# Seven block products in place of eight for gate and up, with half-unit splits and a reordered opening

## The chip, the cores and the metric

One Trainium2 chip, all 8 of its cores. Every core runs the same program on its own data, and the time is the device time of the slowest core, in microseconds (us). Engines are TensorE (PE, with its weight loads as PEld), VectorE (DVE), ScalarE (ACT), GpSimd (POOL) and the DMA queues; most transfers are issued by SyncE (SP).

## The reference, cut to what matters

```
h = concat([meta, x])                      # 16 + 512 tokens, 1024 features
for layer in range(2):
    h = h + 0.5 * swiglu(rms_norm(h, g_ffn1[layer]), w_ffn1_in[layer], w_ffn1_out[layer])
    u = rms_norm(h, g_mix[layer])
    h = h + (attn_mixer(u) if layer == 0 else pool_mixer(u))
    h = h + 0.5 * swiglu(rms_norm(h, g_ffn2[layer]), w_ffn2_in[layer], w_ffn2_out[layer])
return rms_norm(h, g_final)[:, 16:]

def swiglu(h, w_in, w_out):                # w_in: 1024 x 5632, w_out: 2816 x 1024
    u = h @ w_in
    return (silu(u[..., :2816]) * u[..., 2816:]) @ w_out
```

Everything is float32. The change is in the first `swiglu` of layer 0, the only FFN that each core computes for all 528 tokens (the attention needs keys and values of all of them). After the attention a core goes on with its own 64 tokens and 16 before them.

## The kernel before

**Precision by splitting.** A float32 operand becomes two float32r parts, high and low, and each product is three matmuls: high by high, low by high, high by low. ScalarE writes the high part (`w_hi`, a Copy), VectorE subtracts it from the source for the low part (`w_lo`).

**Units.** The weights come as a stream of 300 units of 128 x 1024 floats (512 KB), each by one DMA into a slot. There are 13 slots of `raw` from the start (`RAW`), 8 more (`more_raw`) once the values of the attention are made, and 9 more (`kv_raw`) as keys and values are used up. A slot is fetched again when its unit has been split (SP waits on `lo_ready`). The split units lie in a ring of four places (`RING`), `w_hi` and `w_lo`: unit i can be split when the product of unit i-4 is done.

**The first FFN.** Features lie on partitions, tokens on the free axis. 22 hidden tiles of 128 in three blocks of 8, 8 and 6 (`BLOCKS`). A hidden tile takes two units, one of gate and one of up: per unit 8 steps over the 1024 inputs, 3 matmuls of parts and 2 token halves of 264 columns, so 48 matmuls (`in_step`, L404). VectorE scales both results by `rinv` (L1103), ScalarE applies Silu, VectorE multiplies (L1112) and makes `hid_lo` (L1114) beside ScalarE's `hid_hi` (L858). After each block come 8 output units (L459): 384 matmuls in a block of 8 tiles, 288 in the last, and h is added up (L1120). The normalisation by column (`rinv`) is not applied to x but to the results, so the products start as soon as the first x tile and the first unit are split; the sums of squares, the root and the reciprocal run beside them.

**Order.** All orders are written out by hand; `before_result_of(u)` puts ahead of the work on unit u's result all splits whose ring place comes free before it. After this stage come keys, queries, values and the attention, then two more FFNs of the same splitting but with few tokens (L654, L678), the pooling, and the last FFN, whose weights are used unsplit (L759, L780).

Of the kernel before, what the change touches and what calls it, by code (L numbers as in the profile page):

```python
# [25 lines left out]
P = 128  # L26
# [14 lines left out]
NH = 8  # L41
# [8 lines left out]
RAW = 13  # L50
# [9 lines left out]
BLOCK_F = [sum(BLOCKS[:b]) for b in range(len(BLOCKS))]  # L60
K_AT = BLOCK_AT[-1]
# [21 lines left out]
RANK = {u: i for i, u in enumerate(SPLIT)}  # L83


def last_free(u):

    return max(v for i, v in enumerate(SPLIT) if i < RING or SPLIT[i - RING] < u)
# [4 lines left out]
FIRST_UNITS = (0, 2, 5)  # L93
# [6 lines left out]
C_IDENT, C_ONES, C_MASK, C_BAND, C_SEL = 0, P, 2 * P, 2 * P + 2 * Q, 2 * P + 2 * Q + BANDS  # L100
# [24 lines left out]
_free += [(V_AT + DK - 1 + RING, RAW + s) for s in range(MORE)]  # L125
_free += [(split_when(KV_LAST[j]), RAW + MORE + j) for j in range(KV)]
# [14 lines left out]
def trunk(nc, xT, weights, w_fg, b_fg, pad, gains_d, pool_scale, g_final, consts_d, out):  # L141
    ctx = ExitStack()
    with ctx:
# [11 lines left out]
        consts = sb("consts", [P, C_COLS])  # L155
        gains = sb("gains", [P, 6, DK])
# [60 lines left out]
        first.close()  # L217
        attn = ExitStack()
# [12 lines left out]

        gained = ExitStack()
# [3 lines left out]
        more_raw = sb("more_raw", [P, MORE, UNIT])  # L236

        ident = consts[:, C_IDENT:C_IDENT + P]
        ones = consts[:, C_ONES:C_ONES + P]
# [5 lines left out]
        landed = [sem(f"landed{i}") for i in range(RAW + MORE + KV)]  # L245
# [12 lines left out]
        sums_done, root_ready, rinv_ready = sem("sums_done"), sem("root_ready"), sem("rinv_ready")  # L258
        drained = sem("drained")
# [38 lines left out]
        def raw_of(u):  # L298
            at = SLOT[u]
            if at < RAW:  # L300
                return raw[:, at, :]
            return more_raw[:, at - RAW, :] if at < RAW + MORE else kv_raw[:, at - RAW - MORE, :]
# [7 lines left out]
        def pair(i):  # L310
            return psum[i][:, :, 0:HALF]

# [24 lines left out]
        def first_units():  # L337

            for b, nf in enumerate(BLOCKS):
                for l in range(nf):  # L340
                    yield b, l, BLOCK_AT[b] + 2 * l
# [8 lines left out]
        def _(sp):  # L350
            def fetch(u):

                if LAST[u] is not None:
                    sp.wait_ge(*((lo_ready, RANK[LAST[u]] + 1) if LAST[u] in RANK else (unit_done, LAST[u] + 1)))
                elif RAW <= SLOT[u] < RAW + MORE:
                    sp.wait_ge(unit_done, V_AT + DK)
                elif SLOT[u] >= RAW + MORE:
                    sp.wait_ge(pv_done, KV_LAST[SLOT[u] - RAW - MORE] + 1)
                n = unit_cols(u)
                sp.dma_start(raw_of(u)[:, 0:n], weights[u, :, 0:n]).then_inc(landed[SLOT[u]], 16)  # L360

            sp.dma_start(gains[:, :, :], gains_d).then_inc(gains_landed, 16)
            for k in range(DK):
                sp.dma_start(h[:, k, :], xT[:, k, :]).then_inc(x_landed[k], 16)
                if k in FIRST_UNITS:
                    fetch(FIRST_UNITS.index(k))
            sp.dma_start(consts[:, :], consts_d).then_inc(consts_landed, 16)
            for u in range(len(FIRST_UNITS), UNITS):
                fetch(u)
            for e in range(2):  # L370
# [5 lines left out]
        def _(pool):  # L376
            nc.gpsimd.memset(eps_col[:, :], EPS).then_inc(set_up, 1)
# [12 lines left out]
        def _(pe):  # L390
            def column_sums(at):

                for e in range(2):
                    mm = nc.tensor.matmul(psum[at][:, e, 0:HALF], ones, sumsq[:, e * HALF:(e + 1) * HALF],
                                          start=True, stop=True)
                mm.then_inc(sums_done, 1)

            def in_step(u, at, k):

                whi, wlo = w_hi[:, RANK[u] % RING, :], w_lo[:, RANK[u] % RING, :]  # L400
# [16 lines left out]
            def first_products():  # L417

                for k in range(DK + BEHIND):
                    if k < DK:  # L420
# [3 lines left out]
                        in_step(0, 0, k)  # L424
                    if k >= BEHIND:
                        if k == BEHIND:
                            pe.wait_ge(lo_ready, 2)
                        in_step(1, 1, k - BEHIND)


            for b, nf in enumerate(BLOCKS):
                for l in range(nf):
                    if b == l == 0:
                        first_products()
                        continue
                    for u in (BLOCK_AT[b] + 2 * l, BLOCK_AT[b] + 2 * l + 1):
                        pe.wait_ge(lo_ready, RANK[u] + 1)
                        if u >= 4:
                            pe.wait_ge(drained, u - 3)
                        if u == 3:  # L440
                            pe.wait_ge(root_ready, 1)
                        for k in range(DK):
                            in_step(u, u % 4, k)
                            if u == 2 and k == DK // 2:
                                pe.wait_ge(consts_landed, 16)
                                pe.wait_ge(square_added, DK)
                                column_sums(3)
                for m in range(DK):
                    u = BLOCK_AT[b] + 2 * nf + m
                    pe.wait_ge(lo_ready, RANK[u] + 1)  # L450
                    pe.wait_ge(drained, u - 3)
                    whi, wlo = w_hi[:, RANK[u] % RING, :], w_lo[:, RANK[u] % RING, :]
                    for l in range(nf):
# [3 lines left out]
                        for w, a in ((whi, hid_hi), (whi, hid_lo), (wlo, hid_hi)):  # L457
                            for e in range(2):
                                mm = nc.tensor.matmul(psum[u % 4][:, e, 0:HALF], w[:, blk],  # L459
# [6 lines left out]
            for i in range(DK):  # L466
                pe.wait_ge(lo_ready, RANK[K_AT + i] + 1)
                pe.wait_ge(drained, K_AT + max(i - 1, 0))
# [23 lines left out]
            for k in range(DK):  # L492
                u = Q_AT + k
                pe.wait_ge(lo_ready, RANK[u] + 1)
                whi, wlo = w_hi[:, RANK[u] % RING, :], w_lo[:, RANK[u] % RING, :]
# [7 lines left out]
            def values(i):  # L503

                u = V_AT + i
                pe.wait_ge(lo_ready, RANK[u] + 1)
                if i == 0:
                    pe.wait_ge(drained, V_AT - DK)
# [9 lines left out]
            def turn_values(i):  # L518
                pe.wait_ge(drained, V_AT - DK + i + 1)
# [68 lines left out]
            def project(m):  # L588

                u = O_AT + m  # L590
                if m < O_SPLIT:
                    pe.wait_ge(lo_ready, RANK[u] + 1)
                    whi, wlo = w_hi[:, RANK[u] % RING, :], w_lo[:, RANK[u] % RING, :]
# [45 lines left out]
            def chunk_in(s, j, i):  # L639
                u0, _, n, _ = FFNS[s]  # L640
                u, c = in_unit(u0, j, i), s * NCH + j
                pe.wait_ge(lo_ready, RANK[u] + 1)
# [5 lines left out]
                whi, wlo = w_hi[:, RANK[u] % RING, :], w_lo[:, RANK[u] % RING, :]  # L648
# [19 lines left out]
            def chunk_out(s, j, t):  # L668
                u0, _, n, _ = FFNS[s]
                u, c = out_unit(u0, j, t), s * NCH + j  # L670
                pe.wait_ge(lo_ready, RANK[u] + 1)
                pe.wait_ge(ph_ready, c + 1)
                begin, end = j == 0 and t == 0, j == NCH - 1 and t == 1
                whi, wlo = w_hi[:, RANK[u] % RING, :], w_lo[:, RANK[u] % RING, :]
# [128 lines left out]
        def _(act):  # L803
            split = [0]

            def high_through(u):

                while split[0] < len(SPLIT) and SPLIT[split[0]] <= u:
                    i = split[0]
                    v, n = SPLIT[i], unit_cols(SPLIT[i])  # L810
                    act.wait_ge(landed[SLOT[v]], 16 * (TAKEN[v] + 1))
                    if i >= RING:
                        act.wait_ge(unit_done, SPLIT[i - RING] + 1)
                    nc.scalar.activation(w_hi[:, i % RING, 0:n], raw_of(v)[:, 0:n], ACT.Copy).then_inc(hi_ready, 1)  # L814
                    split[0] += 1

            def before_result_of(u):

                high_through(last_free(u))
# [5 lines left out]
            def squares(stage, k):  # L825
                n = stage * DK + k
                if n >= 2:
                    act.wait_ge(square_added, n - 1)
# [6 lines left out]

            nc.scalar.preload_act_table_set("sqrt_and_others")
            act.wait_ge(gains_landed, 16)
# [643 lines left out]
```

## Time and profile before

| | us |
|---|---|
| median of 3 runs | 865.18 (865.07 to 867.75) |
| the profiled execution, its own time | 861.02 |
| its span on the slowest core, core 1 | 859.2 |
| spans of the 8 cores | 854.9 to 859.2 |
| TensorE busy on core 1 | 816.3 |
| VectorE busy | 470.4 |
| ScalarE busy | 360.0 |

The profile is one execution on its slowest core. A matmul's busy time overlaps its neighbours', so TensorE's pace is read from starts and from the chain, not from mean durations. The chain is followed back from the last instruction; its pieces, added up, give the span.

### The profile page before, as it was taken

What the parts mean: (1) busy time and instruction counts of PE and PEld (TensorE: products, weight loads), DVE (VectorE), ACT (ScalarE), POOL (GpSimd) and SP (SyncE); (2) the same over time, 40 slices, a digit from 0 to 9 for tenths busy, and PEclk for the clock granted to TensorE, in tenths of its full rate; (3) what the DMA queues carried; (4) which work ended last, traced back from release to release, by engine and by line L of the source; (5) the groups of instructions that cost most, each with busy time, mean ns of one, the idle gap of its engine ahead of it and who ended that gap; (6) DMA issues with size and microseconds to landing.
All of it is one profiled execution on the core that took longest, in us unless ns stands there. A gap on an engine that the chain in (4) does not pass through costs nothing.

```text
span 859.2 us, 13386 instructions; the slowest of 8 cores (854.9 to 859.2 us)
## 1 busy us (share of the span) xinstructions
PE 816.3 (95%) x5669; PEld 672.5 (78%) x5669; DVE 470.4 (55%) x571; ACT 360.0 (42%) x495; POOL 4.1 (0%) x12
## 2 busy tenths in 40 slices
PE   5999999999999999999999999999999999999765
PEld 4999999999999999999998888756665666642111
DVE  4754442344443344466536666759998999930001
ACT  5532221222221122244325444568888988821001
POOL 0000000000000000000000000000000000000000
PEclk9999999999999999999999999999999999999998
DMA  8943233233233213234136233699999999999995
GB/s 262 331 135 89 84 98 99 74 98 96 77 99 92 73 58 98 80 119 121 52 98 197 74 99 103 184 335 330 333 334 327 322 330 337 328 340 322 342 323 194
DMA packets 45306, 160.90 MB, mean 187 GB/s; under 512 B 5288, under 2 KB 5544, under 8 KB 45248
## 3 DMA queue, kind: packets, MB, share of 16 engines
q1 hardware_dynamic: 44800, 159.35, 58.0%
q8 instruction: 45, 0.74, 0.4%
q0 software_dynamic: 288, 0.57, 0.3%
q14 instruction: 13, 0.11, 0.0%
q10 hardware_dynamic: 160, 0.13, 0.0%
HBM read 159.77 MB, written 0.26 MB: 186 GB/s over the span
## 4 chain that ended last, share of the span: by engine, by line
PE 85%; DMA 10%; DVE 3%; ACT 1%; issue 1%; SPq 0%; DVEq 0%
PE pair L404 41%; PE pair L459 15%; PE pair L654 14%; PE pair L678 7%; DMA kv_raw<-weights 4%; DMA raw<-weights 3%; DMA more_raw<-weights 2%; PE pair L603 2%; PE pair L498 1%; PE pair L549 1%; PE pair L759 1%; PE pair L579 1%; PE pair L479 1%; PE pair L555 1%; DVE stats L1204 1%
## 5 line engine op out<-in xcount | busy, mean ns | idle before, releaser
L1054 DVE TENSOR_TENSOR w_lo<-raw,w_hi 128x1024 fp32r<-128x1024 f32 (+1 forms) x154 | 185.8, 1210 | 64.7 <-ACT w_hi L814 61.9
L404 PE MATMUL pair<-x_hi,w_hi 128*128 128x264 f32 x960 | 199.9, 289 | 14.7 <-DVE w_lo L1054 10.2
L814 ACT ACTIVATE w_hi<-raw 128x1024 fp32r<-128x1024 f32 (+1 forms) x154 | 160.5, 1043 | 105.4 <-PE pair L459 72.4
L404 PE MATMUL pair<-x_lo,w_hi 128*128 128x264 f32 x960 | 196.8, 287 | 0.0
L404 PE MATMUL pair<-x_hi,w_lo 128*128 128x264 f32 x960 | 195.8, 285 | 0.0
L404 PEld LDWEIGHTS pair<-x_hi,w_hi 128*128 128x128 f32 x960 | 150.3, 191 | 17.2 <-DVE w_lo L1054 11.6
L404 PEld LDWEIGHTS pair<-x_lo,w_hi 128*128 128x128 f32 x960 | 151.0, 190 | 0.0
L404 PEld LDWEIGHTS pair<-x_hi,w_lo 128*128 128x128 f32 x960 | 151.0, 191 | 0.0
L459 PE MATMUL pair<-hid_hi,w_hi 128*128 128x264 f32 x352 | 71.7, 285 | 0.0
L459 PE MATMUL pair<-hid_lo,w_hi 128*128 128x264 f32 x352 | 71.5, 285 | 0.0
L459 PE MATMUL pair<-hid_hi,w_lo 128*128 128x264 f32 x352 | 71.1, 283 | 0.0
L858 ACT ACTIVATE hid_hi<-hid_s 128x528 fp32r<-128x528 f32 x22 | 14.2, 646 | 103.7 <-DVE hid_s L1112 103.7
L654 PE MATMUL pair<-w_hi,px_hi 128*80 128x512 f32 x176 | 55.8, 398 | 1.7 <-DVE w_lo L1054 0.6
L459 PEld LDWEIGHTS pair<-hid_hi,w_lo 128*128 128x128 f32 x352 | 54.7, 189 | 0.0
L654 PE MATMUL pair<-w_lo,px_hi 128*80 128x512 f32 x176 | 54.7, 392 | 0.0
L459 PEld LDWEIGHTS pair<-hid_lo,w_hi 128*128 128x128 f32 x352 | 54.6, 188 | 0.0
L654 PE MATMUL pair<-w_hi,px_lo 128*80 128x512 f32 x176 | 54.4, 390 | 0.0
L459 PEld LDWEIGHTS pair<-hid_hi,w_hi 128*128 128x128 f32 x352 | 54.4, 189 | 0.0
L1054 DVE TENSOR_TENSOR w_lo<-kv_raw,w_hi 128x1024 fp32r<-128x1024 f32 x41 | 49.8, 1223 | 7.1 <-ACT w_hi L814 5.8
L1120 DVE SCALAR_TENSOR_TENSOR h<-pair,h 128x528 f32<-128x528 f32 x24 | 17.0, 708 | 53.9 <-PE pair L459 53.5
L855 ACT ACTIVATE silu_s<-gate_s 128x528 f32<-128x528 f32 x22 | 14.2, 647 | 75.3 <-DVE gate_s L1103 75.3
L814 ACT ACTIVATE w_hi<-kv_raw 128x1024 fp32r<-128x1024 f32 x41 | 43.3, 1057 | 2.2 <-PE pair L678 2.1
(176 smaller groups left out, 850.1 us busy)
## 6 DMA issues: line engine op xcount, KB each, us to landing
raw<-weights SPq DMA_DIRECT2D x178, 512.0 KB, 11.1
kv_raw<-weights SPq DMA_DIRECT2D x59, 512.0 KB, 18.8
more_raw<-weights SPq DMA_DIRECT2D x55, 512.0 KB, 18.5
raw<-weights SPq DMA_DIRECT2D x8, 384.0 KB, 3.5
h<-xT SPq DMA_DIRECT2D x8, 264.0 KB, 9.5
consts<-constants SPq DMA_DIRECT2D x1, 752.0 KB, 11.2
scale_row<-pool_scale POOLq DMA_DIRECT2D x2, 128.0 KB, 7.1
final_row<-g_final POOLq DMA_DIRECT2D x2, 128.0 KB, 8.7
```

The source lines that it names most:

```text
L404: mm = nc.tensor.matmul(psum[at][:, e, 0:HALF], w[:, blk], a[:, k, e * HALF:(e + 1) * HALF], start=(k == 0 and w is whi and a is x_hi), st ...
L459: mm = nc.tensor.matmul(psum[u % 4][:, e, 0:HALF], w[:, blk], a[:, l, e * HALF:(e + 1) * HALF], start=(l == 0 and w is whi and a is hid_hi ...
L479: mm = nc.tensor.matmul(psum[3][0:NH, e, 0:HALF], w[:, at], a[:, k, e * HALF:(e + 1) * HALF], start=(k == 0 and w is wf_hi and a is x_hi), ...
L498: mm = nc.tensor.matmul(psum[2][0:Q, e, :], a[:, k, 0:Q], w[:, e * 512:(e + 1) * 512], start=(k == 0 and a is x_hi and w is whi), stop=(k ...
L603: mm = nc.tensor.matmul(psum[0][0:Q, e, :], a, w[:, at], start=m == i == 0, stop=m == DK - 1)
L654: mm = nc.tensor.matmul(psum[1][0:n, c % 2, :], a[:, k, 0:n], w[:, at], start=(k == 0 and a is px_hi and w is whi), stop=(k == DK - 1 and ...
L678: mm = nc.tensor.matmul(psum[0][0:n, e, :], a[:, c % 2, t, 0:n], w[:, at], start=(begin and a is ph_hi and w is whi), stop=(end and w is wlo))
L814: nc.scalar.activation(w_hi[:, i % RING, 0:n], raw_of(v)[:, 0:n], ACT.Copy).then_inc(hi_ready, 1)
L855: nc.scalar.activation(silu_s[:, :], gate_s[:, :], ACT.Silu).then_inc(silu_ready, 1)
L858: nc.scalar.activation(hid_hi[:, l, :], hid_s[:, :], ACT.Copy).then_inc(hid_hi_ready, 1)
L1054: nc.vector.tensor_tensor(w_lo[:, i % RING, 0:n], raw_of(v)[:, 0:n], w_hi[:, i % RING, 0:n], ALU.subtract).then_inc(lo_ready, 1)
L1120: nc.vector.scalar_tensor_tensor(two(h[:, m, :]), pair(u % 4), 0.5, two(h[:, m, :]), ALU.mult, ALU.add)\
```

## The change

For 20 of the 22 hidden tiles gate and up are computed as one 2 x 2 block product with seven products in place of eight. The rows of blocks are gate and up, the inner index the two halves of the 1024 inputs, the columns the two token halves. A product is 512 inputs by 264 tokens: 4 steps by 3 matmuls, 12 in all, so 84 for a tile where there were 96. VectorE forms four combinations of weight halves for each tile, in place in the raw slots, and four combinations of x once. Partial results are carried between the five PSUM banks of a tile by three ScalarE copies and one to SBUF, and by two VectorE additions.

```
 def group(b, l, g):                                    # TensorE
     for j in range(PRODUCTS):
         step = STEP[u, j]
         pe.wait_ge(lo_ready, step + 1)
         ...  # j == 2 waits copied 4g+1, j == 4 copied 4g+3, j == 6 copied 4g+4
         to = bank(n, (A_, Z_, B_, A_, B_, C_, D_)[j])
         for k in range(DK // 2):
             for i, (w, a) in enumerate(((whi, xs_hi), (whi, xs_lo), (wlo, xs_hi))):
                 mm = nc.tensor.matmul(to, w[:, blk], a[:, j, k, :], start=j < 2 and k == i == 0, ...)

 def combine_weights(u, j):                             # VectorE, after the split of product j
     if j == 0:
         nc.vector.tensor_tensor(a11, a11, a21, ALU.subtract).then_inc(w_combined, 1)
         dve.wait_ge(w_combined, 4 * g + 1)
         nc.vector.tensor_tensor(a21, a21, a22, ALU.add).then_inc(w_combined, 1)
     elif j == 1:
         nc.vector.tensor_tensor(a21, a22, a11, ALU.subtract).then_inc(w_combined, 1)
     else:                                              # j == 3
         nc.vector.tensor_tensor(a12, a12, a21, ALU.subtract).then_inc(w_combined, 1)

 def group(b, l, g):                                    # VectorE
     before_result_of(u, 0)
     hidden_rest(f - 1)                                 # hid_lo, 528 columns
     before_result_of(u, 4)
     up_s[:, HALF:T] = bank(n, B_) + gate_s[:, 0:HALF]  # after product 4
     before_result_of(u, 5)
     gate_s[:, HALF:T] = bank(n, C_) + gate_s[:, 0:HALF]    # after product 5
     before_result_of(u, 6)
     hid_s[:, HALF:T] = up_s[:, HALF:T] * silu_s[:, HALF:T]
     hid_s[:, 0:HALF] = bank(n, D_) * silu_s[:, 0:HALF]     # after product 6

 def group(b, l, g):                                    # ScalarE
     before_result_of(u, 0);  bank(n, B_) = bank(n, A_)     # after product 0
     hidden(f - 1);           gate_s[:, 0:HALF] = bank(n, Z_)
     before_result_of(u, 1);  bank(n, C_) = bank(n, B_)     # after product 2
     before_result_of(u, 2); before_result_of(u, 3)
     silu_s[:, 0:HALF] = Silu(bank(n, A_))                  # after product 3
     before_result_of(u, 4);  bank(n, D_) = bank(n, B_)     # after product 4
     before_result_of(u, 5); before_result_of(u, 6)
     silu_s[:, HALF:T] = Silu(gate_s[:, HALF:T])
```

(The last two are written short: an assignment stands for one instruction with its waits.) The ring of splits now turns by half units: eight half places, a split of 512 columns for each product, so `before_result_of(u, j)` in a tile does the splits of the next tile, each as soon as the product eight places back is done.

The opening is rewritten. x must be normalised before it is combined, so squares, sums, root and reciprocal come first, then `normed` (VectorE) and splits of x, two tiles in the old manner (`plain_products`, 192 matmuls), and the combinations of x:

```
 nc.vector.memset(gate_s[:, 0:512], 1.0).then_inc(warm_ready, 1)
 for k in range(DK):
     add_squares(0, k)
 low_steps(1)
 column_rinv(0)
 normed(0)
 for k in range(DK):
     if k + 1 < DK:
         normed(k + 1)
     normed_low(k)
     if k in (1, 3, 5):
         low_steps(2 + k // 2)
 combine_x(1); combine_x(4); combine_x(2)
 combined_low(1); combined_low(2)
 plain_hidden(0); hidden_rest(0)
 before_result_of(2)
 combine_x(6); combined_low(4); combined_low(6)
 before_result_of(3)
 plain_hidden(1)
```

TensorE runs 9 float32 matmuls of 512 columns ahead of the column sums and 6 behind them, of ones by ones, whose result is not used (`keep_warm`). SP issues all eight x tiles ahead of the first unit, the constants come after unit 4, and `ones` is set by GpSimd. The combinations of x take room from the slots: `raw` has 7, and 6 more (`freed_raw`) open when the last gate and up product is done, so there are 13 again from there on.

## Rows read from the trace of the kernel before

**Rows 1.** The page, busy time, share and instructions of each engine.
```profile
PE 816.3 (95%) x5669; PEld 672.5 (78%) x5669; DVE 470.4 (55%) x571; ACT 360.0 (42%) x495; POOL 4.1 (0%) x12
```

**Rows 2.** The chain in order of time: start us, us, what.
```profile
15.03 14.84 PE pair L404 x108
29.86 0.89 PE pair L394 x4
30.75 78.09 PE pair L404 x642
108.84 46.73 PE pair L459 x384
155.57 93.42 PE pair L404 x768
249.00 46.73 PE pair L459 x384
295.73 70.06 PE pair L404 x576
365.79 34.90 PE pair L459 x288
...
775.49 19.37 DMA raw<-weights
```

**Rows 3.** Windows: stretch, us, PE, PEld, DVE, ACT, POOL busy, PEclk, DMA share, GB/s.
```profile
10.00:12.00 2.00, 2.00 (x11) 2.00 (x11) 0.89 (x2) 0.74 (x1) 0.00 (x0) 1.00 0.86 290
...
18.00:20.00 2.00, 2.00 (x18) 2.00 (x17) 1.85 (x3) 2.00 (x5) 0.00 (x0) 1.00 1.02 329
...
155.00:249.00 94.00, 94.00 (x775) 94.00 (x774) 40.86 (x46) 24.98 (x31) 0.00 (x0) 1.00 0.30 88
...
482.00:551.00 69.00, 65.52 (x610) 57.27 (x608) 45.69 (x81) 33.20 (x75) 0.00 (x0) 1.00 0.33 97
...
568.00:657.00 89.00, 88.36 (x401) 57.44 (x402) 80.73 (x87) 74.66 (x92) 0.00 (x0) 1.00 0.99 333
```

**Rows 4.** Groups by form, VectorE: busy us, mean ns, idle before.
```profile
L1054 DVE TENSOR_TENSOR w_lo<-raw,w_hi 128x1024 fp32r<-128x1024 f32 x146 | 178.2, 1224 | 60.9 <-ACT w_hi L814 58.0
...
L1112 DVE TENSOR_TENSOR hid_s<-up_s,silu_s 128x528 f32<-128x528 f32 x22 | 15.6, 709 | 2.7 <-DVE up_s L1103 0.5
...
L1314 DVE TENSOR_TENSOR x_pool<-pair,gains 128x256 f32<-128x256 f32 x2 | 0.8, 425 | 1.7 <-PE pair L711 1.7
```

**Rows 5.** Groups by form, ScalarE.
```profile
L814 ACT ACTIVATE w_hi<-raw 128x1024 fp32r<-128x1024 f32 x146 | 153.9, 1055 | 105.4 <-PE pair L459 72.4 <-PE pair L404 19.4 <-PE pair L654 6.2
L855 ACT ACTIVATE silu_s<-gate_s 128x528 f32<-128x528 f32 x22 | 14.2, 647 | 75.3 <-DVE gate_s L1103 75.3
```

**Rows 6.** Timeline, VectorE: start us, us, what, count.
```profile
14.88 2.26 DVE L1069 SCALAR_TENSOR_TENSOR x_lo<-h,gains,x_hi 128x528 fp32r<-128x528 f32 x3
...
25.55 3.14 DVE L1079 TENSOR_TENSOR sumsq<-sumsq,square 128x528 f32<-128x528 f32 x4
28.73 2.36 DVE L1054 TENSOR_TENSOR w_lo<-raw,w_hi 128x1024 fp32r<-128x1024 f32 x2
31.60 3.45 DVE L1084 RECIPROCAL rinv<-square 128x528 f32<-128x528 f32 x1 [0.52 <-ACT square L833]
...
488.10 1.25 DVE L1194 TENSOR_TENSOR_SCAN cum<-consts,e_buf 80x528 f32<-80x528 f32 x1
489.39 0.70 DVE L1196 TENSOR_TENSOR e_buf<-pair,cum 80x528 f32<-80x528 f32 x1
```

**Rows 7.** Timeline, ScalarE: the split of the third unit in the opening.
```profile
17.06 1.06 ACT L814 ACTIVATE w_hi<-raw 128x1024 fp32r<-128x1024 f32 x1 [0.72 <-DMA raw<-weights]
```

**Rows 8.** DMA view of 0 to 60 us: rate in 40 slices of 1.5 us.
```profile
GB/s 0 80 203 293 242 253 231 314 334 337 342 350 330 332 352 333 370 282 299 352 341 352 355 300 341 339 325 360 229 265 180 35 281 33 169 180 11 90 251 8
```

**Rows 9.** Timeline, a hand-over from ScalarE to VectorE.
```profile
110.44 0.65 ACT L858 ACTIVATE hid_hi<-hid_s 128x528 fp32r<-128x528 f32 x1 [5.06 <-DVE hid_s L1112]
...
111.11 0.71 DVE L1114 TENSOR_TENSOR hid_lo<-hid_s,hid_hi 128x528 fp32r<-128x528 f32 x1 [0.71 <-ACT hid_hi L858]
```

More of the change, by code:

```diff
@@ L427, in first_products @@
                             pe.wait_ge(lo_ready, 2)
[L428 to L447 removed]
+                        plain_step(1, 1, k - BEHIND)
@@ L448, in _ @@
+            pe.wait_ge(set_up, 1)
+            pe.wait_ge(warm_ready, 1)
+            keep_warm(WARM[0])
+            pe.wait_ge(square_added, DK)
+            column_sums(3)
+            keep_warm(WARM[1])
+            plain_products()
+            g = 0
+            for b, nf in enumerate(BLOCKS):
+                for l in range(PLAIN if b == 0 else 0, nf):
+                    group(b, l, g)
+                    g += 1
                 for m in range(DK):
                     u = BLOCK_AT[b] + 2 * nf + m
-                    pe.wait_ge(lo_ready, RANK[u] + 1)
@@ new lines, in combined_high, with plain_silu, hidden @@
+            def combined_high(j):
+                act.wait_ge(x_combined, {1: 1, 2: 3, 4: 3, 6: 4}[j])
+                nc.scalar.activation(xs_hi[:, j, :, :], combination(j), ACT.Copy).then_inc(x_combined_hi, 1)
+            def plain_silu(f):
+                act.wait_ge(unit_done, 2 * f + 1)
+                if f > 0:
+                    act.wait_ge(hid_made, 2 * f)
+                nc.scalar.activation(two(silu_s[:, :]), pair(2 * f), ACT.Silu).then_inc(silu_ready, 2)
+            def hidden(f):
+                b = max(b for b in range(len(BLOCKS)) if BLOCK_F[b] <= f)
+                act.wait_ge(hid_made, 2 * f + 2)
+                if b > 0 and f == BLOCK_F[b]:
+                    act.wait_ge(unit_done, BLOCK_AT[b])
+                nc.scalar.activation(hid_hi[:, f - BLOCK_F[b], :], hid_s[:, :], ACT.Copy).then_inc(hid_hi_ready, 1)
@@ new lines, in _ @@
+            combined_high(1)
+            combined_high(2)
+            plain_silu(0)
+            hidden(0)
+            before_result_of(2)
+            combined_high(4)
+            combined_high(6)
+            before_result_of(3)
+            plain_silu(1)
+            g = 0
+            for b, nf in enumerate(BLOCKS):
+                for l in range(PLAIN if b == 0 else 0, nf):
+                    group(b, l, g)
+                    g += 1
+                before_result_of(BLOCK_AT[b] + 2 * nf)
+                hidden(BLOCK_F[b] + nf - 1)
@@ L1116, in _ @@
+            combined_low(6)
+            before_result_of(3)
+            plain_hidden(1)
+            g = 0
+            for b, nf in enumerate(BLOCKS):
+                for l in range(PLAIN if b == 0 else 0, nf):
+                    group(b, l, g)
+                    g += 1
+                before_result_of(BLOCK_AT[b] + 2 * nf)
+                hidden_rest(BLOCK_F[b] + nf - 1)
                 for m in range(DK):
```

452 lines of the change are left out of this document (341 added, 111 removed).

## The prediction

> **What bounds the kernel now.** I read the page first: TensorE is busy for 95% of the span, VectorE for 55% [rows 1]. The chain in order of time says where that counts. From 15.03 to 400.69 us it is TensorE without a break: two matmul lines and one pair of column sums [rows 2]. In the gate and up stretches 768 matmuls take 93.42 us and 576 take 70.06, both 0.1216 us each; the output products go at the same pace (46.73 for 384). A hidden tile is 96 of them, 11.68 us. In that stage VectorE works 40.86 us of 94, 43% [rows 3]. Then the tail: 97 GB/s and a DMA share of 0.33 from 482 to 551, but 333 GB/s and 0.99 from 568 to 657 [rows 3], and DMA in the chain from 775.49 [rows 2]. The stream is held back by slots until the attention frees more, then runs at its limit to the end. The change leaves units, their number and the number of slots from there on alone. So what the first stage saves moves the opening of those slots and everything behind it: it passes to the end one for one, and only times up to 401 us have to be worked out.
>
> **Durations.** VectorE: a two-source instruction takes 1224 ns for 1024 columns and 709 for 528 [rows 4], 1.04 ns a column and 0.16 fixed: 0.69 us for 512, 0.435 for 264 (256 from PSUM are 425 [rows 4]), 1.26 for 1056. Two independent splits start 1.14 apart (2.36 for two, less 1.22), so a follower starts some 0.08 before its forerunner ends; with a wait on its own last result it starts 0.04 after the end (488.10 + 1.25 to 489.39), with two waits 0.10 (four additions in 3.14, 0.71 each) [rows 6]. A hand-over between engines costs 0.03 (111.09 to 111.11) [rows 9]. ScalarE: 1055 ns for 1024 and 647 for 528 [rows 5], so 0.63 for 512 and 0.43 for 264. No row has a copy from PSUM to PSUM: below, 0.43 as said; above, the 0.63 of a 512-column one. I take 0.43, as column counts decide all these rows.
>
> **TensorE per tile.** 84 by 0.1216 is 10.21 us, 1.46 a product. That takes for granted that twelve matmuls in a row into one bank run as fast as today's alternation; 0.1216 is the nearest row on this shape.
>
> **VectorE per tile.** Removed: two full splits, two scalings. New: 7 half splits and 4 combinations of 512 columns, 11 x 0.69 = 7.6; `hid_lo` 0.71; four instructions of 264, 1.74. Sum 10.05, as much as TensorE has. So the order of waits decides, and I lay it out in program order from the start of the split for the next tile's product 0:
> - split 0 to 0.69, combination to 1.48, second to 2.25, `hid_lo` to 2.90;
> - split 1 needs ScalarE's high part, which needs the second combination: 2.25 + 0.03 + 0.63 + 0.03 = 2.95, so to 3.64; third combination to 4.4;
> - split 2 needs a high part of that: nothing is queued between, so VectorE idles 0.7, then to 5.8; split 3 to 6.4, fourth combination to 7.2, split 4 to 7.8, first addition to 8.2, split 5 to 8.8, second addition to 9.15, split 6 to 9.75, the two products of `hid_s` to 10.1 and 10.45.
> The next split 0 can start about there: 10.35 with followers overlapping, 10.5 to 10.6 if the instructions with two to four waits lose the overlap. I take **10.45 us**. The early splits lie a whole tile ahead of their use, so TensorE is not kept waiting by them. Its gates are the copies: ScalarE's last one (bank B to D) comes after the high part of split 4 and ends at 6.9 on this clock, so product 6 ends at 8.4, and products 0 and 1 of the next tile follow. The other copies have a product of 1.46 to hide in. ScalarE's own sum is 7 x 0.63 + 3 x 0.43 + 0.43 + 0.65 + 2 x 0.43 = 7.6 us, not a bound. A tile thus takes 10.45 where it took 11.68.
>
> **Opening.** (1) x arrives first: eight tiles and the gains, 2.19 MB. Before, the third unit was the 3.22nd MB in issue order and was split from 17.06 [rows 7], when by the rate row 4.1 MB had come [rows 8]: transfers behind it share the bandwidth, some 0.75 MB on average over the opening. So the last x tile is there when 2.9 MB have come, 13.3 us, and unit 0 at 14.8. (2) Squares and additions end at 14.7 and the column sums (0.89 [rows 2]) at 15.6, but ScalarE first makes unit 0's high part, to 15.85; root to 16.6; VectorE's low part to 17.1, reciprocal 3.45 [rows 6]: `rinv` at 20.55. (3) `normed(0)`, 0.75, its high parts 0.8: 22.2. (4) VectorE then does six `normed` at 0.745 (three such start 0.745 apart [rows 6]), 4.5; low parts 4 x 0.72 + 4 x 0.63 = 5.4; three full splits, 3.4: x is ready at 35.5. TensorE's two tiles are then ended some 2.9 + 11.7 later, at 50, where they ended at 38.8 (30.75 and 66 of 0.1216). (5) VectorE still owes, before the first split of the cycle above, four combinations of x and four low parts of 1056 (10.1), hidden work 2.1, 7 half splits and 4 weight combinations 7.6, three round trips over ScalarE 2.1, less overlaps: 21.5, so the cycle starts at **57.0**. ScalarE's first copy comes late with it, and TensorE, ready at 50, stands still for about 5 us in the first group. `keep_warm` lies in time in which nothing else runs on TensorE: nine of 512 columns are nine times 0.86 at the pace of the column sums (0.89 for 528) and up to twice that at first, ending about when the sums can start; a cost of up to 1 us I put in the range.
>
> **Sum.** A block of n tiles ends n-1 cycles after the cycle's start, plus 8.4. Block 1 (six tiles): 57.0 + 52.25 + 8.4 = 117.65, before 108.84: +8.8. Block 2: the cycle starts 1.4 after the output units end (addition into h, one more half split): 1.4 + 73.15 + 8.4 = 82.95 against 93.42: -10.5. Block 3: 1.4 + 52.25 + 8.4 = 62.05 against 70.06: -8.0. The output stretches stay: seven tiles of the first output unit, 5.1 us, cover the last tile's `hid_lo`, which is 3.2 behind its product. Together **-9.7**. The profiled execution's 861.0 becomes 851.3; the median of the runs lies 4.2 above the profiled one, so I forecast **855.5**. Seven slots in place of 13 cost nothing: the stage draws 88 GB/s [rows 3] and seven units are 35 us of work.
>
> **Rivals.**
> - *VectorE decides, and slowly.* 16 instructions a tile, most with waits; if every one pays 0.10 on top and none overlaps, the period is 10.05 + 1.6 + 0.7, 12.3; half of that excess is 11.4. 17 periods count: at 11.4 that is +16 on my sum, 872 by the runs. It decides for slower from 11.02 on (9.7 / 17 over 10.45). For it: sum and TensorE's time are equal, so no slack takes up anything. Against: back-to-back splits do overlap [rows 6].
> - *TensorE decides.* If waits cost nothing, 10.21 a tile and 1.5 us or so less in each block: 17 x 0.24 = 4.1 less, and with an x that lands 2 us sooner 849.
> - *The opening takes back all.* If the opening costs 9 us more than I have (each of its some 45 VectorE steps late by 0.2), 864.5: no change. The later blocks still gain.
> - *Half clock in the opening.* At 10 to 12 us 11 matmuls started in 2 us, at 18 to 20 us 18 [rows 3]: the 1.2 and 2.4 GHz paces (0.22 and 0.1216), though the granted clock column says 1.00 in both. While VectorE paces units 0 and 1, TensorE is in use about half the time; at 0.22 it would need 2.6 us a step, 21 in place of 13.3 for eight. But it waits 5 us afterwards anyhow, so 2 to 3 us reach the end: 858.
> The Trainium skill (TensorE: Matmul & The Clock Gate, on HAM oscillation) says that waits between bursts of matmuls drop the clock to half; the slow first pace in this trace agrees with a cold start, and no row here shows a drop later. It would make this last case out of mine.
>
> **How the numbers follow.** My sum or near it (faster, 850 to 861) 0.55; TensorE decides or the opening is shorter 0.15; half clock 0.06; opening takes all back 0.10; VectorE slow 0.14. Range 848 to 867: below the sum the second rival's 849, above it half of the slow rivals. A measurement of this kernel tells 0.3%, 2.6 us: faster 0.75, same 0.10, slower 0.15.
>
> **What would show it.** VectorE busy above 95% within a gate and up block, with idle time ended by ScalarE's `w_hi`; tile period 10.45; TensorE idle of about 5 us near 55 us, then a little in each tile ended by a copy; `rinv` at 20.5; block ends at 118, 247 (117.65 + 46.73 + 82.95) and 356; tail unchanged but earlier. Wrong if a copy in PSUM takes twice as long, if matmuls into one bank are slower, or if x lands late.

## The result, and the profile after

The changed kernel takes 852.68 us (median of 4 runs, 852.14 to 854.14) against 865.12; the ratio is 0.9853, 95% interval 0.9829 to 0.9877. The forecast was 855.5, a ratio of 0.989. The profiled execution took 852.99, its span is 850.4 on core 1. Some executions of any kernel here are some per cent longer, with a lower granted clock on one or both halves of the chip; medians quote all executions of a kernel, while ratios and their intervals leave those out.

The page's first line answers to [rows 1]: 210 matmul records fewer, and VectorE 91 us busier. (20 x 12 is 240 fewer, and the 30 records more are the 15 matmuls of ones, which leave two records each.)

```profile
PE 802.6 (94%) x5459; PEld 646.7 (76%) x5459; DVE 561.6 (66%) x788; ACT 434.3 (51%) x703; POOL 4.3 (1%) x13
```

The chain in order of time (start, us, what) answers to [rows 2]:

```profile
63.51 52.73 PE pair L587 x432
116.23 46.72 PE pair L621 x384
162.95 81.66 PE pair L587 x672
244.61 46.72 PE pair L621 x384
291.32 61.24 PE pair L587 x504
352.57 34.88 PE pair L621 x288
```

Block 1's products end at 116.23, where they ended at 108.84: the first block loses 7.4 us. Block 2 takes 81.66 for 93.42 (-11.8), block 3 61.24 for 70.06 (-8.8) [rows 2]. Together -13.2, and the last output product ends at 387.45, 13.2 sooner. On the average of the eight cores block 1 ends at 116.05 (108.20 before) and the stage 12.8 us sooner. 81.66 us for 672 matmuls is 0.1215 each: TensorE runs these blocks without a break, a tile in 10.21 us.

One whole cycle of VectorE in block 2, from one tile's first split to the next one's (timeline: start, us, engine, what):

```profile
184.45 0.68 DVE L1288 TENSOR_TENSOR w_lo<-raw,w_hi 128x512 fp32r<-128x512 f32 x1
185.17 0.69 DVE L1302 TENSOR_TENSOR raw<-raw 128x512 f32<-128x512 f32 x1
185.89 0.69 DVE L1304 TENSOR_TENSOR raw<-raw 128x512 f32<-128x512 f32 x1
186.50 0.70 DVE L1389 TENSOR_TENSOR hid_lo<-hid_s,hid_hi 128x528 fp32r<-128x528 f32 x1
187.28 0.69 DVE L1288 TENSOR_TENSOR w_lo<-raw,w_hi 128x512 fp32r<-128x512 f32 x1
188.01 0.69 DVE L1306 TENSOR_TENSOR raw<-raw 128x512 f32<-128x512 f32 x1
189.40 1.29 DVE L1288 TENSOR_TENSOR w_lo<-raw,w_hi 128x512 fp32r<-128x512 f32 x2 [0.70 <-ACT w_hi L982]
...
194.17 0.42 DVE L1415 TENSOR_TENSOR hid_s<-pair,silu_s 128x264 f32<-128x264 f32 x1
194.51 0.68 DVE L1288 TENSOR_TENSOR w_lo<-raw,w_hi 128x512 fp32r<-128x512 f32 x1
...
197.48 0.69 DVE L1288 TENSOR_TENSOR w_lo<-raw,w_hi 128x512 fp32r<-128x512 f32 x1 [0.22 <-ACT w_hi L982]
...
204.70 0.69 DVE L1288 TENSOR_TENSOR w_lo<-raw,w_hi 128x512 fp32r<-128x512 f32 x1
```

184.45 to 194.51 is 10.06 us, 0.15 below TensorE's 10.21. The only idle time is 0.70 ahead of the third split, where its high part on ScalarE waits for the combination just before. VectorE gains 0.15 us a tile on TensorE until it has caught up: in the next tile it waits 0.22 us more for `w_hi`, and the cycle takes 10.19 us (194.51 to 204.70), TensorE's pace.

The opening (VectorE's timeline, some of its rows):

```profile
16.32 1.23 DVE L1288 TENSOR_TENSOR w_lo<-raw,w_hi 128x1024 fp32r<-128x1024 f32 x1 [1.71 <-ACT w_hi L982]
17.46 3.44 DVE L1341 RECIPROCAL rinv<-square 128x528 f32<-128x528 f32 x1
20.94 1.45 DVE L1346 SCALAR_TENSOR_TENSOR xa<-h,gains,rinv 128x528 f32<-128x528 f32 x2
...
35.74 1.26 DVE L1363 TENSOR_TENSOR xa<-xa 128x1056 f32<-128x1056 f32 x1
...
56.25 1.28 DVE L1288 TENSOR_TENSOR w_lo<-raw,w_hi 128x512 fp32r<-128x512 f32 x2
```

`rinv` is there at 20.9, x is split at 35.7, the cycle's first split starts at 56.86 (the second of the pair at 56.25). What TensorE waited for up to block 3 (engine, line, releaser, us, times, longest):

```profile
PE pair L524 <- DVE xq_lo L1353: 3.7, 3, 2.5
...
PE pair L587 <- ACT pair L1038: 2.0, 1, 2.0
...
PE pair L587 <- ACT pair L1048: 0.7, 1, 0.7
PE pair L587 <- ACT pair L1058: 0.3, 1, 0.3
```

The last three are the copies between banks in the first group; counted by the starts of matmuls they are a standstill of 3.4 us (54.1 to 56.2, 59.2 to 60.1, 63.1 to 63.5). Windows of the opening (columns as in [rows 3]):

```profile
23.00:29.00 6.00, 4.33 (x19) 3.75 (x20) 5.88 (x12) 4.34 (x10) 1.71 (x3) 0.60 0.88 284
29.00:36.00 7.00, 7.00 (x51) 6.96 (x51) 6.87 (x10) 2.62 (x4) 0.00 (x0) 0.86 0.48 135
```

The granted clock falls to half in this stretch, after TensorE stood still from 21.0 to 23.4 and while it had work for part of the time only. It is 1.00 from 23 to 24, when the first six matmuls start 0.12 us apart, and 0.50 from 25 to 30.9, when they start 0.22 apart; then they start 0.12 apart again. The standstills ahead of the column sums (12.3 to 14.7) and in the first group (54.1 to 56.2) left it at 1.00.

### The profile page after: what moved, and what is told of

The parts are those of the page before. It is cut to its first block, busy times and chain, and to the rows that moved or that the text cites. A ratio compares the mean times of both kernels' runs of the same rounds, so it can differ in the third digit from the quotient of the medians.

```text
span 850.4 us, 13696 instructions; the slowest of 8 cores (847.5 to 850.4 us)
## 1 busy us (share of the span) xinstructions
PE 802.6 (94%) x5459; PEld 646.7 (76%) x5459; DVE 561.6 (66%) x788; ACT 434.3 (51%) x703; POOL 4.3 (1%) x13
## 4 chain that ended last, share of the span: by engine, by line
PE 79%; DMA 10%; DVE 7%; ACT 2%; issue 1%; SPq 1%; DVEq 0%; ACTq 0%
PE pair L587 23%; PE pair L621 15%; PE pair L816 14%; PE pair L503 11%; PE pair L840 7%; DMA more_raw<-weights 5%; DMA kv_raw<-weights 4%; PE pair L765 2%; DVE w_lo L1288 1%; PE pair L660 1%; PE pair L921 1%; DMA raw<-weights 1%; PE pair L711 1%; ACT w_hi L982 1%; PE pair L741 1%
## 5 line engine op out<-in xcount | busy, mean ns | idle before, releaser
L982 ACT ACTIVATE w_hi<-raw 128x512 fp32r<-128x512 f32 (+2 forms) x215 | 162.0, 768 | 123.0 <-PE pair L621 69.6
L1288 DVE TENSOR_TENSOR w_lo<-raw,w_hi 128x512 fp32r<-128x512 f32 (+2 forms) x215 | 183.6, 864 | 34.2 <-ACT w_hi L982 32.1
L587 PE MATMUL pair<-xs_hi,w_hi 128*128 128x264 f32 x560 | 159.1, 284 | 2.9 <-ACT pair L1038 2.0
L587 PE MATMUL pair<-xs_lo,w_hi 128*128 128x264 f32 x560 | 159.4, 285 | 0.0
L587 PE MATMUL pair<-xs_hi,w_lo 128*128 128x264 f32 x560 | 158.7, 283 | 0.0
L587 PEld LDWEIGHTS pair<-xs_hi,w_hi 128*128 128x128 f32 x560 | 105.4, 188 | 3.5 <-DVE w_lo L1288 2.6
L587 PEld LDWEIGHTS pair<-xs_hi,w_lo 128*128 128x128 f32 x560 | 105.4, 188 | 0.0
L587 PEld LDWEIGHTS pair<-xs_lo,w_hi 128*128 128x128 f32 x560 | 105.2, 188 | 0.0
L503 PE MATMUL pair<-x_hi,w_hi 128*128 128x264 f32 x256 | 53.7, 291 | 4.3 <-DVE kv L1520 3.5
L503 PE MATMUL pair<-x_lo,w_hi 128*128 128x264 f32 x256 | 52.0, 285 | 0.0
## 6 DMA issues: line engine op xcount, KB each, us to landing
consts<-constants SPq DMA_DIRECT2D x1, 688.0 KB, 14.2
```

The costliest lines, as they stand in the source:

```text
L503: mm = nc.tensor.matmul(psum[at][:, e, 0:HALF], w[:, blk], a[:, k, e * HALF:(e + 1) * HALF], start=(k == 0 and w is whi and a is x_hi), st ...
L587: mm = nc.tensor.matmul(to, w[:, blk], a[:, j, k, :], start=j < 2 and k == i == 0, stop=k == DK // 2 - 1 and i == 2, skip_group_check=True)
L982: nc.scalar.activation(ring_of(step)[0][:, 0:source.shape[-1]], source, ACT.Copy).then_inc(hi_ready, 1)
L1288: nc.vector.tensor_tensor(lo[:, 0:n_cols], source, hi[:, 0:n_cols], ALU.subtract).then_inc(lo_ready, 1)
```

## The experiments

Every one is the changed kernel with the edit shown. The ratio is to the kernel before in the same rounds (867.66 us beside the first four runs, 860.55 on the second chip); block ends are read from the chain on the slowest core, and where cores differ by as much as the effect, averages of all eight are given beside them. The changed kernel itself was not run again beside the first four, so their times stand beside the 852.68 of the first measurement.

**Is VectorE the bound, and by how much is it not?**

```
                 nc.vector.tensor_tensor(up_s[:, HALF:T], bank(n, B_), gate_s[:, 0:HALF], ALU.add).then_inc(summed, 1)
+                nc.vector.tensor_tensor(sumsq[:, 0:512], rinv[:, 0:512], rinv[:, 0:512], ALU.add)
```

> One more VectorE instruction of 512 columns in each of the 20 tiles (rinv + rinv into a tile that nobody reads then), placed behind the first addition. Theory A: a tile takes TensorE's 10.21 us and VectorE's free-running cycle is 10.06, so only 0.15 us is free; with 0.60 more the cycle is 10.66, 0.45 above TensorE's, 17 times, less what VectorE is ahead at a block's start: +5 to +8 us, 858 to 861; TensorE shows waits on a ScalarE copy or w_lo in late tiles of a block, none in the first. Theory B: VectorE has slack of a half microsecond and more, as its busy share of 86% in a block suggests: under +1 us, 853.

Measured: 857.48 us, ratio 0.989 (0.9874 to 0.9905). The chain:

```profile
118.43 46.73 PE pair L621 x384
249.04 46.73 PE pair L621 x384
358.33 34.88 PE pair L621 x288
```

Block 1 ends 2.2 us later; block 2 takes 249.04 - 118.43 - 46.73 = 83.88, 2.2 more, block 3 62.56, 1.3 more: 5.7 us to the end of the stage (5.6 on the average of eight cores), 4.8 in the median. TensorE waits for the copy from bank B to D eleven times, 2.3 us:

```profile
PE pair L587 <- ACT pair L1058: 2.3, 11, 0.2
```

By the starts of matmuls, each of the five such waits in block 2 costs 0.35 to 0.39 us. VectorE's cycle, from first split to first split:

```profile
209.16 0.68 DVE L1288 TENSOR_TENSOR w_lo<-raw,w_hi 128x512 fp32r<-128x512 f32 x1
...
219.83 0.67 DVE L1288 TENSOR_TENSOR w_lo<-raw,w_hi 128x512 fp32r<-128x512 f32 x1
```

It is 10.67, the expected 10.66, and 0.46 above TensorE's 10.21: one instruction of 0.6 us a tile turns the bound round. Theory A holds for the mechanism and the 5 to 8 us, though the whole time stays half a microsecond under its 858: what is free is 0.15 us a tile, although VectorE is busy in the changed kernel for only 69.89 of block 2's 81.66 us, 86%.

The opposite edit takes most of VectorE's combinations of weights away (the kernel leaves out 448 of 512 columns of each, so its results are wrong):

```
-                    nc.vector.tensor_tensor(a11, a11, a21, ALU.subtract).then_inc(w_combined, 1)
+                    nc.vector.tensor_tensor(a11[:, 0:64], a11[:, 0:64], a21[:, 0:64], ALU.subtract).then_inc(w_combined, 1)
 ...  # and so the other three
```

> The four combinations of weights of each tile cover 64 columns in place of 512, which leaves most of each combination out. VectorE loses 4 x 0.47 us a tile. Theory A: the tile stays at TensorE's 10.21 us, so the three blocks' groups keep 81.7 us for eight tiles, and only the opening, which VectorE paces, gets shorter, by its six combinations at most, 2 to 2.8 us: 850 to 851. Theory B: VectorE still sets the period somewhere: block 2 below 81.6 us, and more than 3.5 us in all.

Measured: 849.69 us, ratio 0.9803 (0.9786 to 0.9821). The chain:

```profile
113.07 46.72 PE pair L621 x384
159.78 81.66 PE pair L587 x672
...
288.16 61.24 PE pair L587 x504
```

Blocks 2 and 3 take 81.66 and 61.24, as before the edit to 0.01 us: there VectorE's work is free to lose 1.9 us a tile and nothing comes of it. All of the 3.2 us are block 1's (3.2 on the average of eight cores too, 3.0 in the median), a little more than the 2.8 expected. The standstill in the first group is gone too; TensorE then runs through from 35.06 but for a tenth of a microsecond. So in the blocks it is TensorE, in the opening VectorE.

**What sets the opening?**

```
-                nc.vector.reciprocal(rinv[:, :], square[:, 0, :]).then_inc(rinv_ready, 1)
+                (nc.vector.reciprocal(rinv[:, :], square[:, 0, :]) if stage else
+                 nc.vector.tensor_copy(rinv[:, :], square[:, 0, :])).then_inc(rinv_ready, 1)
```

> The opening's reciprocal is a copy of 528 columns (0.43 us for 3.45), so x is scaled by the wrong number. Theory A: VectorE sets the opening from the last x tile to the first group, so all of the 3.0 us reaches the end of block 1 and of the kernel: 849.7, block 1 ends at 113.2. Theory B: TensorE or the landing of the units takes over soon: under 1.5 us.

This kernel leaves out the reciprocal, so its results are wrong too. Measured: 850.0 us, ratio 0.9802 (0.9786 to 0.9817), 2.7 less in the median. On the average of eight cores `rinv` stands 2.8 us sooner (17.95 for 20.71) and block 1 ends 2.7 us sooner (113.33 for 116.05). That is theory A, 849.7 and 113.2, but for 0.3 us of its 3.0. The slowest core alone, core 2, shows less: block 1 ends there at 114.33 (116.23), 1.9 us sooner. There the squares were added 0.9 us later, the matmuls of ones had ended 4.6 us before the sums, and the column sums ran at the half pace (granted clock 0.50), 2.13 us for what took 1.16:

```profile
15.57 2.13 PE L493 MATMUL pair<-sumsq,ones 128*128 128x264 f32 x4 [4.61 <-DVE sumsq L1336]
```

So the root ended 1.5 us later (18.43 for 16.89) and `rinv` stood at 18.9 in place of 20.9, 2.0 sooner; 1.9 of it reach the end of block 1. Both ways all that is won up to `rinv` arrives, to 0.1 us. VectorE's order does set the opening, and the landing of x and the column sums stand ahead of it with their own spread from core to core.

```
-WARM = (9, 6)
+WARM = (0, 0)
```

> None of the 15 matmuls of ones. Theory A: the opening is VectorE's; the column sums run at the 1.2 GHz pace, 0.9 us later, and everything behind them shifts by that: +0.9 us, the first tiles' matmuls start at 0.22 us intervals until about 31 us as they do now. Theory B: without them TensorE comes to full pace later, the two plain tiles end after 56 us in place of 51, and TensorE becomes the late one: +3 to +6 us.

Measured: 853.5 us, ratio 0.9842 (0.9827 to 0.9858), no difference that can be told from the changed kernel's 0.9853. The sums take 2.10 us in place of 1.16 on every core; on the slowest, core 0, the root ends 0.9 later than on the changed kernel's slowest, and a part of that is hidden, since the reciprocal also waits for VectorE's first split: block 1 ends at 116.61, 0.4 later. On the average of eight cores `rinv` and the end of block 1 are both 0.7 us later, near theory A's 0.9. The matmuls of ones buy 0.7 us; the clock drops after them anyway.

**Is it the twelve matmuls?**

```
-                    for k in range(DK // 2):
+                    for k in [*range(DK // 2)] * (2 if j == 0 else 1):
```

> Product 0 of each of the 20 tiles is computed twice, the second time over the first, so a tile has 96 matmuls as before the change, and nothing else differs. Theory A: the change saves 12 matmuls of 0.1216 us in each of 20 tiles, 29.2 us, and its opening takes back 16: with the twelve put back the kernel is slower than before by some 14 to 16 us (1.46 x 20 less the standstill of 3.4 us that they fill in part, so 27 to 29 us over the changed kernel), and a tile takes 11.67. Theory B: part of the gain per tile comes from elsewhere, such as fewer changes of bank or of weights: then it stays below 11.6 a tile or the sum misses by more than 3 us.

The whole time is 915.61 us, on a third chip, where the changed kernel takes 885.83 and the kernel before 876.28. On that chip the granted clock falls in the attention and after it (0.89 on core 0 of the changed kernel from 560 to 760 us), which disturbs every whole time, before's too; so only the first stage on core 0 is read, whose clock is 1.00 from 64 to 400 us, beside the changed kernel on the same chip and core. The chain, core 0, with the product computed twice:

```profile
169.88 93.34 PE pair L587 x768
...
309.94 70.00 PE pair L587 x576
379.94 34.88 PE pair L621 x288
```

and of the changed kernel:

```profile
116.06 46.73 PE pair L621 x384
162.79 81.66 PE pair L587 x672
...
291.16 61.24 PE pair L587 x504
352.40 34.88 PE pair L621 x288
```

93.34 for eight tiles is the kernel before's 93.42 [rows 2], 70.00 its 70.06. Block 3 ends 27.5 us later, in the expected 27 to 29, and 379.94 is 14.2 later than before's 365.79 [rows 2], which was measured on another chip: that is about the price of the opening with the standstill filled. The twelve matmuls are all of the gain, and matmuls one after another into one bank run no slower than alternating ones.

**Can the standstill in the first group be had?** Three orders of the sixth combination of x and of the copies. The first:

```
-            combined_high(6)                      # ahead of the last plain tile's Silu
 ...
                 nc.scalar.activation(bank(n, B_), bank(n, A_), ACT.Copy).then_inc(copied, 1)
+                if g == 0:
+                    combined_high(6)
 ...                                               # VectorE: combined_low(6) behind hidden_rest(f - 1)
```

> The changed kernel itself, as the measure for the two beside it, in the same rounds: 852 to 853.5; block ends at 116.2, 244.6 and 352.6 to 0.5 us.

> The high and low parts of the sixth combination of x, which product 6 of the first group needs, are made after the first group's first copy (ScalarE) and after its hid_lo (VectorE), in place of ahead of the last plain tile's Silu. Theory A: TensorE stands still for 3.4 us in the first group because the copies come late in ScalarE's order; now the first copy comes 1.1 us sooner and 1 to 2 us of the 3.4 go, all of them reach block 1's end (114.2 to 115.2), 851 to 852. Theory B: the work is only moved, another copy comes late instead: no change.

Measured on a second chip: the changed kernel 847.39, ratio 0.9849 (0.9836 to 0.9863), 5 us under the 852 to 853.5 expected, its block ends 0.6 us above (116.80, 245.18, 353.14); this one 846.77, ratio 0.9846 (0.9832 to 0.9859), the same within what can be told. By the chain block 1 ends sooner on seven of eight cores, from 0.03 us on core 2 to 1.57 on core 0, and 0.5 later on core 5. That is 0.4 us on average (115.47 for 115.89), where theory A expected 1 to 2, and less than the spread between cores. TensorE's waits move to other copies:

```profile
PE pair L587 <- ACT pair L1050: 1.6, 1, 1.6
PE pair L587 <- ACT pair L1060: 1.3, 1, 1.3
```

(L1050 and L1060 are here the copies from B to C and from B to D.) More theory B than A: the work is moved.

The second, `sixth_on_gpsimd`, has the same order, and GpSimd computes the combination and its low part:

```
+            pool.wait_ge(x_combined, 3)
+            nc.gpsimd.tensor_tensor(combination(6), combination(6), combination(2), ALU.subtract).then_inc(x_combined, 1)
+            pool.wait_ge(x_combined_hi, 4)
+            nc.gpsimd.tensor_tensor(xs_lo[:, 6, :, :], combination(6), xs_hi[:, 6, :, :], ALU.subtract).then_inc(x_sixth, 1)
```

> As late_sixth, and the sixth combination and its low part are computed by GpSimd, which has nothing else to do then. Theory A: VectorE is rid of 2.5 us in the stretch that it sets, TensorE's standstill in the first group shrinks by 2 to 3.4 us: block 1 ends at 113 to 114.2, 849.5 to 851. Theory B: GpSimd needs several us for 1056 columns and is late for product 6, or slows VectorE while both read SBUF: no gain or a loss of some us.

Measured: 867.16 us, ratio 1.008 (1.0067 to 1.0094): 0.8% slower than before, 2.3% slower than the changed kernel on this chip. GpSimd's two rows and VectorE's beside them, on core 3:

```profile
39.28 3.42 POOL L483 TENSOR_TENSOR xb<-xb 128x1056 f32<-128x1056 f32 x1 [14.34 <-DVE xb L1375]
56.29 2.94 POOL L485 TENSOR_TENSOR xs_lo<-xb,xs_hi 128x1056 fp32r<-128x1056 f32 x1 [13.60 <-ACT xs_hi L1018]
```
```profile
40.35 3.46 DVE L1382 TENSOR_TENSOR xs_lo<-xb,xs_hi 128x1056 fp32r<-128x1056 f32 x1
...
56.96 2.82 DVE L1308 TENSOR_TENSOR raw<-raw 128x512 f32<-128x512 f32 x1
```

The VectorE instruction that runs beside each takes 3.46 in place of 1.26 and 2.82 in place of 0.69, and ends 1.1 and 0.6 us after GpSimd's: GpSimd takes 2.5 us of work over, and VectorE waits 4.3 us for it. On the four other cores, whose granted clock is below 1 (0.91) only between 60 and 80 us, block 1 ends at 118.15 to 119.83, 1.9 to 3.9 us later than in the changed kernel. That explains 2 to 4 us of the 19.8 lost. The rest is on cores 2 to 5, whose granted clock is below 1 for a long time behind the first group (here core 3):

```profile
80.00:100.00 20.00, 20.00 (x150) 20.00 (x149) 16.17 (x27) 12.03 (x26) 0.00 (x0) 0.81 0.30 103
100.00:200.00 100.00, 100.00 (x741) 100.00 (x741) 55.31 (x86) 36.21 (x67) 0.00 (x0) 0.81 0.27 85
200.00:300.00 100.00, 100.00 (x796) 100.00 (x795) 66.69 (x107) 46.48 (x89) 0.00 (x0) 0.94 0.33 106
```

All six runs of this kernel lie between 866.1 and 869.3, so it was not one unlucky execution; in each of them four or six cores, not always the same, have a mean clock of 0.961 or less. Why they get less clock after such an opening stays open: no experiment changes only that.

The third makes the first group's copies earlier in ScalarE's order still:

```
+                if not early:                     # early: g == 0
                     before_result_of(u, 0)
 ...
                 nc.scalar.activation(bank(n, B_), bank(n, A_), ACT.Copy).then_inc(copied, 1)
+                if early:
+                    before_result_of(u, 0)
 ...              # likewise the copy B to C ahead of split 1's high part, B to D ahead of split 4's
```

> The changed kernel once more, as the measure on this chip: 0.983 to 0.988 of before.

> late_sixth, and in the first group ScalarE makes each copy between banks ahead of the high parts that stand before it (the sixth combination's high part comes behind the second copy between banks). Theory A: TensorE's standstill in the first group, 3.4 us after the change and about 2.9 in late_sixth, goes down to 1 us or less, block 1 ends 1.5 to 3 us sooner than in the changed kernel. Theory B: the splits' high parts now come late and VectorE, 0.15 us a tile under TensorE, carries the delay through the block: no gain over late_sixth.

On the third chip, by core 0's chain: block 1 ends at 116.48, the changed kernel's at 116.06; on the average of cores 0 to 3 it is 0.5 us later. The first copy is early now (52.68 for 55.48), but product 6's copy is not, and TensorE waits 2.3 us for it where theory A expected a standstill of 1 us or less. The copy stands behind the high parts of splits 2 and 3, and these wait 2.48 us for a combination.

```profile
60.38 1.15 ACT L982 ACTIVATE w_hi<-raw 128x512 fp32r<-128x512 f32 x2 [2.48 <-DVE raw L1316]
...
61.70 0.38 ACT L1067 ACTIVATE pair<-pair 128x264 f32<-128x264 f32 x1
```

That is theory B: VectorE's work in the opening has a certain length, and as far as these three orders show, an order only chooses which copy comes late. The whole times of that chip are 885.83 for the changed kernel, 885.61 for this one and 876.28 for before. The changed kernel was expected at 0.983 to 0.988 of before and took 1.1% more (its nine executions lie between 883.76 and 890.19). Its cores 0 to 3, with mean clocks of about 0.95, as in the kernel before, still need some 14 us less than there; its cores 6 and 7 have 0.88 where the kernel before has 0.92, and need some 9 us more. Nothing was run that separates the change from the clock there, so whether the change is worth having on a chip whose cores get less clock stays open.

**Does the gain reach the end?** The first two profiles are 13.2 us apart at the end of the stage but only 8.8 in span.

> The kernel before, profiled once more, for the tail. Between the end of the values in the attention (548.1 us before, 533.2 after) and the end lie 311.1 us before and 317.2 after, while the stream reads 331 GB/s before and 326 after on average. Theory A: the 6 us are chance of the first profile of before, whose own time (861.0) lies 4 us under its median: this time the stretch takes 315 to 318 us. Theory B: the change makes the stream slower: 311 again.

Measured on the second chip: own time 859.91, span 858.1. From the start of the output projection to the end (551.74 of 859.2 us before, 536.86 of 850.4 after: 307.5 and 313.5) it is now 308.9 before, and 307.6 for the changed kernel on the same chip:

```profile
549.18 4.34 PE pair L603 x18
```
```profile
537.36 4.34 PE pair L765 x18
```

Spans there are 858.1 and 845.0, 13.1 apart, and the medians 860.55 and 847.39, 13.2 apart. Counted from the end of the values, as the expectation counts, the stretch is 312.6 before and 311.3 after: not theory A's 315 to 318, and though near theory B's 311, the changed kernel on the same chip needs no more, so the change does not slow the stream. What differs is the rate from 560 to 800 us: 326 GB/s in the changed kernel's first profile and 325 to 327 in the four experiments of the first round, but 332 on the second chip, beside 329 for the kernel before there and 331 in the kernel before's first profile. That profile's own time, 861.02, lies outside the 864.42 to 867.75 of the four executions that the ratio rests on, and near the second chip's times. So the 8.8 compares two executions with different stream rates, and the medians are the measure; where the rate of the first profile came from is not on record.

## Why the prediction was right, and where it was off

The median lies in the range and went the way forecast, but the bound in the blocks was not the one that the sum was built on, and part of the agreement is luck.

**The pass to the end, one for one.** Right: 13.2 at the end of the stage (12.8 on the average of cores), 12.4 in the medians of the first measurement and 13.2 on the second chip. The 4.2 us put on top, because the kernel before's median lay above its profiled execution, are the kernel before's alone: the changed kernel's median lies 0.3 under its profiled one. So spans and medians tell different gains, 8.8 and 12.4, and the forecast, 9.7 under the median, is compared with the medians.

**TensorE's 10.21 a tile.** Right, with 0.1215 a matmul into one bank, and shown to be the whole gain by putting the twelve back.

**VectorE's cycle, taken as 10.45 and as the bound.** This is the step that failed: the cycle measured 10.06, and TensorE's 10.21 was the bound. The durations were right (0.69, 0.43, 0.70). Wrong were the gaps. I had put 0.10 behind an instruction that waits for two semaphores, read from the sums of squares, so 0.79 from the first split to its combination; in the trace it is 0.72 (184.45 to 185.17), as for one wait. And I had taken it that instructions with several waits lose the overlap with their forerunner; they keep it (0.34 from one instruction of 264 columns to the next). The last product of `hid_s` ends 10.14 after the cycle's start, where I had 10.45, and the next split starts 0.08 before that end. Since 10.06 is below 10.21, TensorE takes VectorE's place as the bound, and 17 cycles at 0.24 less are 4.1 us, my second rival's number; the sum with 10.21 would have been -13.8, measured are -13.2. The case that came true in the blocks was that rival, which I had given 0.15. That its sum came out within 0.6 us at the end of the stage is no merit of the choice: VectorE's measured cycle lies 0.15 us a tile under TensorE's, and mine lay 0.24 above it.

**The opening.** `rinv` 20.9 (20.55 predicted), x split at 35.7 (35.5), plain tiles ended at 51.1 (50), the cycle's start 56.86 (57.0). Standstill 3.4 us, not 5: the copy from bank A to B stands ahead of the cycle's waits and came at 55.70. The unit that the root waits for landed at 15.2 (14.8). Block 1 ended at 116.23 (117.65), of which 1.2 us are the five cycles at 0.24 less.

**A copy from PSUM to PSUM.** Taken as 0.43, measured 0.375 (in block 2):

```profile
L1038 ACT ACTIVATE pair<-pair 128x264 f32<-128x264 f32 x8 | 3.0, 375 | 5.8 <-PE pair L587 5.8
```

**Half clock in the opening.** I gave 0.06 to the case in which it happens and costs 2 to 3 us. It happened (24 to 31 us), and as far as the trace tells it cost nearly nothing: both plain tiles still ended only 1 us after my time for them at full pace, and TensorE stood still in the first group afterwards, waiting for copies that come late in ScalarE's order. No run has this stretch at full clock, so that is argued. The rule that I had cited from the Trainium skill (TensorE: Matmul & The Clock Gate, on HAM oscillation) agrees with this trace: the clock went down, to a granted 0.50, 0.7 us after the end of a standstill of 2.4 us between bursts.

**VectorE slow; the opening takes all back.** Neither came, but the first was near: one instruction more makes VectorE the bound, and costs 5.7 us in the stage.

**What would show it.** I named VectorE above 95% busy in a block; it is 86%, as its idle time of 0.70 in each tile and its light last tile before the output units count in the block's share. By my own cycle, 0.7 idle in 10.45, the share could not have passed 93%, so that sign could not have come. Nor did the tile period of 10.45, or a wait for a copy in each tile: in the changed kernel TensorE waits for copies in the first group alone. The last output stretch starts at 352.6, where I had 356.

## What to carry to other kernels

When a change moves work from TensorE to VectorE and the sums come out equal, write the busier engine's instructions down in program order, with starts and not durations: followers that wait for nothing new start before the end of their forerunner (0.60 us apart for 0.69), and 0.4 us in gaps over 16 instructions decided here which engine is the bound. A block product with seven products saves an eighth of the matmuls and no more, and whatever must be ready before the first product (here a normalisation that used to run beside them) can take back more than half: 29.2 us saved, 16 lost. A busy share of 86% was no slack here, as much of the rest is a round trip inside each cycle.

## What the runs showed of the hardware that was not expected

- GpSimd's `tensor_tensor` of 1056 float32 columns takes 2.9 to 3.4 us, VectorE's 1.26, and a VectorE instruction of two inputs started beside it ends only 0.6 to 1.1 us after GpSimd's.
- A ScalarE copy of 264 columns from bank to bank takes 0.375 us, from PSUM to SBUF 0.39.
- Nine matmuls of ones that ended 2.3 to 3.6 us ahead of the column sums had them run in 1.16 us on all eight cores; without them they took 2.10. The six behind the sums, ending 2.4 us before the first product, did not keep the clock from falling 0.7 us into the products. Leaving all out moved the end of block 1 by 0.7 us.
- With two instructions moved to GpSimd the granted clock stays at 0.81 on four cores from 100 to 200 us, 2 and 3 in one half of the chip and 4 and 5 in the other, and at 1.00 on the other four.
- The same two kernels are 4.6 and 5.3 us shorter on the second chip than in the first measurement (865.12 and 860.55, 852.68 and 847.39), with the same ratio, 0.985. On the third, with a lower granted clock, the ratio of the medians is 1.011.
